# Streams of 416 columns with carried convolution history, in a five-stream decoder layer

## What was changed

Five streams of 416 columns each (52 times 8). Rows of `hy` lose the 4 columns of history in front, so that they lie 416 bf16 elements apart, as do the rows of `big` and `qp` (before 422, 418 and 422). The first stream, which drops its 16 meta columns after the mixer, starts its moving rows at column 0, 8 or 16. The mixer no longer multiplies the last columns of the stream before: the last 3 columns of `B_x` (`CARB`) and the last 2 of `A_c * A_x` (`CARZ`) are copied by VectorE from stream to stream, the former into PSUM ahead of the product, which begins at column 32 of its bank. The ring has 11 slots instead of 10; `fp` 14 buffers instead of 15, `qp` 4 instead of 5. The first four input loads go to the queues as SP, Pool, Pool, Pool (before Pool, Pool, Pool, SP), the parameters' load follows the first of them, and what is worked out from the parameters comes after the first weights. All numbers of the tables of nominal times are new (not shown).

```diff
-SIZES = [418, 418, 416, 414, 414]
+SIZES = [416, 416, 416, 416, 416]
-NM = 418
-HW = NM + 4
+NM = 416
 FW = NM + 4
-NW = 10
+PO = 32
+NW = 11
-NF = 15
-NQ = 5
+NF = 14
+NQ = 4
-TAIL_A = 278
+TAIL_A = 280
-EARLY = {0: 2, 1: 2}
+EARLY = {0: 2, 1: 3}
...
-        HY = [sb(f"hy{i}", [128, 16 * HW], BF16) for i in range(3)]
+        HY = [sb(f"hy{i}", [128, 16 * NM], BF16) for i in range(3)]
...
-        CARH = sb("CARH", [128, KC, 4], BF16)
+        CARB = sb("CARB", [128, KC, 3], F32)
+        CARZ = sb("CARZ", [128, KC, 2], F32)
-        QP = sb("qp", [128, NQ, FW], BF16)
+        QP = sb("qp", [128, NQ, NM], BF16)
...
-            if halo:
-                cp(hbf[s][:, :, 0:4], CARH[:, :, :], 32, ["CARH"], [R_h(k, s) for k in range(KC)])
             for kc in range(KC):
-                stt(hbf[s][:, kc, 4 + o:4 + n], xs_view(st, kc, o, n), pcol(gvi, kc), rv[0:m],
+                stt(hbf[s][:, kc, o:n], xs_view(st, kc, o, n), pcol(gvi, kc), rv[0:m],
                     ALU.mult, ALU.mult, m, [R_xs(st, kc), rv, "par"], [R_h(kc, s)])
-            if halo and not st.last:
-                cp(CARH[:, :, :], hbf[s][:, :, n:n + 4], 32, [R_h(k, s) for k in range(KC)], ["CARH"])
...
-            for i, a in enumerate(((0, 2 + o), (2 + o, 4 + o))[h]):
+            za = max(0, o - 8)
+            for i, (a, po) in enumerate((((0, PO), (za, 0)), ((za, 0), (o, 0)))[h]):
                 ps = newp()
-                mm_split(ps[0:4 + n - a], 4 + n - a, [wv(w, (i * KC + k) * 128, 128) for k in range(KC)],
-                         [hbf[s][:, k, a:4 + n] for k in range(KC)], [R_h(k, s) for k in range(KC)], w, ps,
+                mm_split(ps[po:po + n - a], n - a, [wv(w, (i * KC + k) * 128, 128) for k in range(KC)],
+                         [hbf[s][:, k, a:n] for k in range(KC)], [R_h(k, s) for k in range(KC)], w, ps,
                          4 if j == 0 else 1, ("ma", st.i) if h == i else None)
...
+            cp(pbx[PO - 3:PO], CARB[:, j, :], 3, [("CARB", j)], [pbx])
+            if not st.last:
+                cp(CARB[:, j, :], pbx[PO + n - 3:PO + n], 3, [pbx], [("CARB", j)])
             for k in range(3):
-                stt(cb[0:q1], pbx[1 + k:1 + k + q1], pcol(9 + k, j), cb[0:q1], ALU.mult, ALU.add, q1,
+                stt(cb[0:q1], pbx[PO - 3 + k:PO - 3 + k + q1], pcol(9 + k, j), cb[0:q1], ALU.mult, ALU.add, q1,
                     [pbx, cb] + DP, [cb])
...
-            tt(z[o:n + 2], pax[0:m + 2], z[o:n + 2], ALU.mult, m + 2, [pax, z], [z])
+            tt(z[za + 2:n + 2], pax[0:n - za], z[za + 2:n + 2], ALU.mult, n - za, [pax, z], [z])
+            if not o:
+                cp(z[0:2], CARZ[:, j, :], 2, [("CARZ", j)], [z])
+            if not st.last:
+                cp(CARZ[:, j, :], z[n:n + 2], 2, [z], [("CARZ", j)])
...
-        first(-999.0, load_x, STREAMS[0], ["pool", "pool", "pool", "sp"], [])
+        first(-999.0, load_x, STREAMS[0], ["sp", "pool", "pool", "pool"], [])
```

More of the change, by code:

```diff
@@ L252, in _nominal @@
     return list(zip(STARTS[g], ENDS[g], LOADS[g]))
-CLASSES = {"first": (0, -600.21),
-           "load": (0, 496.87),
-           "out": (0, 21.01),
-           "post": (1, 123.84),
-           "pre": (1, 76.5),
-           "weights": (2, -152.73),
-           "work": (0, 128.39)}
+CLASSES = {"first": (0, -106.93),
+           "load": (0, 103.1),
+           "out": (0, 5.27),
+           "post": (1, -19.21),
+           "pre": (1, -32.86),
+           "weights": (2, 9.8),
+           "work": (0, 44.63)}
 def _fm(w, cols):
@@ L302 @@
 BEGIN = 1.1
+BEGIN_POOL = 2.6
 DMA_RATE = 20e3
@@ L446, in finalize @@
         t_free = {e: BEGIN for e in self.ENGS}
+        t_free["pool"] = BEGIN_POOL
         line = sorted((o for o in ops if o.line), key=lambda o: (-o.prio, -o.idx))
@@ L676, in build_program @@
         sems = {n: ctx.enter_context(nc.semaphore(n)) for n in semnames}
-        hbf = [HY[s][:, 0:KC * HW].rearrange("p (k t) -> p k t", k=KC) for s in range(3)]
-        mgbf = [HY[s][:, KC * HW:2 * KC * HW].rearrange("p (k t) -> p k t", k=KC) for s in range(3)]
+        hbf = [HY[s][:, 0:KC * NM].rearrange("p (k t) -> p k t", k=KC) for s in range(3)]
+        mgbf = [HY[s][:, KC * NM:2 * KC * NM].rearrange("p (k t) -> p k t", k=KC) for s in range(3)]
         y32 = [HY[s][:, :].bitcast(F32).rearrange("p (k t) -> p k t", k=KC) for s in range(3)]
@@ L720, in fn @@
                 return ins
-            dur = nk * (n / 2400.0 + 0.0026)
+            dur = nk * (n / 2400.0 + 0.0018)
             return S.op("pe", fn, reads, writes, dur, prio=prio)
@@ L761, in cp @@
                         0.155 + n / 960.0, prio=prio)
-        S.prio = -1000.0
-        S.dma("sp", lambda e: e.dma_start(out=par[:, :], in_=par_d[:, :]), [], ["par"], 70e3)
-        S.prio = 0.0
         S.op("dve", lambda e: e.memset(ones[:, :], 1.0 / D), [], ["ones"], 0.1)
         S.op("dve", lambda e: e.memset(CAR[:, :], 0.0), [], [("CAR", j) for j in range(KC)], 0.1)
-        S.op("dve", lambda e: e.memset(CARH[:, :, :], 0.0), [], ["CARH"], 0.1)
+        S.op("dve", lambda e: e.memset(CARB[:, :, :], 0.0), [], [("CARB", j) for j in range(KC)], 0.1)
         S.op("dve", lambda e: e.memset(cst[:, 0:1], EPS), [], ["cst"], 0.1)
@@ L771, in build_program @@
         act(cst[:, 2:3], cst[:, 0:1], AF.Ln, 1, ["cst"], ["warm"])
-        ts(dpar[:, 0:8], par[:, 14 * 8:15 * 8], 0.5, None, ALU.mult, None, 8, ["par"], ["dpar0"])
-        ts(dpar[:, 8:16], par[:, 15 * 8:16 * 8], 0.5, None, ALU.mult, None, 8, ["par"], ["dpar1"])
-        act(dpar[:, 16:24], par[:, 16 * 8:17 * 8], AF.Exp, 8, ["par"], ["dpar2"], scale=-1.0)
-        ts(dpar[:, 16:24], dpar[:, 16:24], 1.0, None, ALU.add, None, 8, ["dpar2"], ["dpar2"])
-        act(dpar[:, 16:24], dpar[:, 16:24], AF.Ln, 8, ["dpar2"], ["dpar2"])
-        ts(dpar[:, 16:24], dpar[:, 16:24], -RG_C, None, ALU.mult, None, 8, ["dpar2"], ["dpar2"])
-        ts(dpar[:, 24:32], par[:, 1 * 8:2 * 8], 0.5, None, ALU.mult, None, 8, ["par"], ["dpar3"])
-        ts(dpar[:, 32:40], par[:, 5 * 8:6 * 8], 0.5, None, ALU.mult, None, 8, ["par"], ["dpar4"])
-        ts(dpar[:, 40:48], dpar[:, 16:24], 0.5, None, ALU.mult, None, 8, ["dpar2"], ["dpar5"])
-        ts(dpar[:, 48:56], par[:, 3 * 8:4 * 8], 0.5, None, ALU.mult, None, 8, ["par"], ["dpar6"])
         DP = ["par", "dpar6", "dpar0", "dpar1", "dpar2", "dpar3", "dpar4", "dpar5", "cst"]
@@ L814, in load_x @@
                 dst = XS[st.s][:, k0 * st.n:(k0 + step) * st.n]
+                if st.i == 0 and k0 == step:
+                    S.dma("sp", lambda e: e.dma_start(out=par[:, :], in_=par_d[:, :]), [], ["par"], 70e3)
                 S.dma(eng[k0 // step % len(eng)], lambda e, dst=dst, src=src: e.dma_start(out=dst, in_=src), after,
@@ L828, in keep_warm, with pre_norm @@
             kept.clear()
-        def pre_norm(st, gvi, o, halo):
+        def pre_norm(st, gvi, o):
             s, n = st.s, st.n
@@ L975, in gu @@
             else:
-                rhs = [hbf[s][:, k, 4 + o:4 + st.n] for k in range(KC)]
+                rhs = [hbf[s][:, k, o:st.n] for k in range(KC)]
                 rd = [R_h(k, s) for k in range(KC)]
@@ L1025, in ma @@
             turn = ("turn", st.i, j % 2)
-            act(cb[0:n], pbx[4:4 + n], AF.Identity, n, [pbx, turn] + DP, [cb], scale=pcol(12, j), bias=pcol(13, j), psum=True)
-            act(z[o:n + 2], pac[0:m + 2], AF.Identity, m + 2, [pac], [z], psum=True)
+            act(cb[0:n], pbx[PO:PO + n], AF.Identity, n, [pbx, turn] + DP, [cb], scale=pcol(12, j), bias=pcol(13, j), psum=True)
+            za = max(0, o - 8)
+            act(z[za + 2:n + 2], pac[0:n - za], AF.Identity, n - za, [pac], [z], psum=True)
+            cp(pbx[PO - 3:PO], CARB[:, j, :], 3, [("CARB", j)], [pbx])
+            if not st.last:
+                cp(CARB[:, j, :], pbx[PO + n - 3:PO + n], 3, [pbx], [("CARB", j)])
             for k in range(3):
-                stt(cb[0:q1], pbx[1 + k:1 + k + q1], pcol(9 + k, j), cb[0:q1], ALU.mult, ALU.add, q1,
+                stt(cb[0:q1], pbx[PO - 3 + k:PO - 3 + k + q1], pcol(9 + k, j), cb[0:q1], ALU.mult, ALU.add, q1,
                     [pbx, cb] + DP, [cb])
@@ L1044, in ma @@
             if st.last:
-                cp(SO[:, j, 64:80], pbx[4 + q1:4 + n], 16, [pbx, "stT"], [("SO", j)])
-                cp(SO[:, j, 98:101], pbx[4 + q1 - 3:4 + q1], 3, [pbx, "stT"], [("SO", j)])
+                cp(SO[:, j, 64:80], pbx[PO + q1:PO + n], 16, [pbx, "stT"], [("SO", j)])
+                cp(SO[:, j, 98:101], pbx[PO + q1 - 3:PO + q1], 3, [pbx, "stT"], [("SO", j)])
                 cp(SO[:, j, 16:32], z[2 + q1:2 + n], 16, [z, "stT"], [("SO", j)])
@@ L1076, in mg @@
                 mm_group(pg[0:m], m, [wv(w, (bb * KC + k) * 128, 128) for k in range(KC)],
-                         [hbf[s][:, k, 4 + o:4 + n] for k in range(KC)],
+                         [hbf[s][:, k, o:n] for k in range(KC)],
                          [R_h(k, s) for k in range(KC)] + [w], [pg])
@@ L1087, in mo @@
```

(21 more changed lines are left out.)

## The program it belongs to

```python
# one layer, D_MODEL = 1024, D_FF = 2816, 16 meta tokens + 2048 prompt tokens per sequence
x = x + 0.5 * rmsnorm(swiglu(rmsnorm(x, g1), w_gate1, w_up1, w_down1), g1_post)
u = rmsnorm(x, g_mix) @ w_in            # columns: A_b | A_c | A_x | B_x | B_gate | g_A | g_B
conv_a = dwconv3(A_c * A_x)             # token t needs t, t-1, t-2
y_a = (A_b * conv_a) @ w_out_a
conv_b = dwconv4(B_x) + b               # token t needs t .. t-3
y_b = (gelu(B_gate) * rglru(conv_b)) @ w_out_b      # a scan along the tokens
x = x + rmsnorm((sigmoid(g_A) * y_a + sigmoid(g_B) * y_b) @ w_o, g_mix_post)
x = x + 0.5 * rmsnorm(swiglu(rmsnorm(x, g2), w_gate2, w_up2, w_down2), g2_post)
# y_prompt drops the 16 meta tokens; the last conv rows and the scan's state are outputs too
```

## The kernel as it stood

| what | value |
|---|---|
| median of 3 runs | 1547.79 us |
| the profiled execution's own time | 1543.06 us |
| its span in the trace, slowest core | 1541.5 us |
| TensorE (PE) busy | 1523.3 us, 99%, 8811 matmuls |
| VectorE (DVE) busy | 792.8 us, 51% |
| ScalarE (ACT) busy | 752.7 us, 49% |
| chain that ended last | PE 93%, DMA 3%, DVE 1%, ACT 1%, issue 1% |
| mean granted clock of the eight cores | 0.996 to 0.998 |

### One profiled run, no edit

How to read it: one execution, slowest core, us unless ns; L and a number is a source line. 1 busy time by engine, 2 the same in 40 slices (tenths; PEclk the granted TensorE clock), 3 DMA queues, 4 the chain that set the end, 5 groups by cost and what they waited for, 6 DMA issues and landing times.

```text
span 1541.5 us, 26792 instructions; the slowest of 8 cores (1537.2 to 1541.5 us)
## 1 busy us (share of the span) xinstructions
PE 1523.3 (99%) x8811; PEld 848.6 (55%) x8811; DVE 792.8 (51%) x1437; ACT 752.7 (49%) x1287; POOL 233.4 (15%) x439
## 2 busy tenths in 40 slices
PE   8999999999999999999999999999999999999998
PEld 4555555555555555555555555555555555555556
DVE  6422008888676657623401661036756787744114
ACT  4311136599956677414313541246666578452124
POOL 4010011010111111011101111121112111211110
PEclk9999999999999999999999999999999999999999
DMA  9899566878776677779687886666667555655553
GB/s 189 196 195 210 152 165 176 193 148 210 179 186 168 172 202 169 210 178 215 151 212 174 278 267 176 180 198 194 162 210 236 169 182 172 223 182 182 174 192 144
DMA packets 79031, 291.71 MB, mean 189 GB/s; under 512 B 8816, under 2 KB 8944, under 8 KB 78896
## 3 DMA queue, kind: packets, MB, share of 16 engines
q0 software_dynamic: 61616, 224.40, 59.7%
q1 hardware_dynamic: 17280, 65.59, 11.0%
HBM read 291.05 MB, written 61.30 MB: 229 GB/s over the span
## 4 chain that ended last, share of the span: by engine, by line
PE 93%; DMA 3%; DVE 1%; issue 1%; ACT 1%; DVEq 0%; ACTq 0%; POOLq 0%; SPq 0%
PE P L718 93%; DMA wring<-wsc 1%; DMA wsc<-wring 1%; DVE hy L750 1%; DMA wring<-wall 1%; DMA xs<-xin 0%; ACT fp L732 0%; DVE fp L750 0%; DVE fp L736 0%; ACT qp L732 0%; DVE big L736 0%; ACT L732 0%; DVE xs L760 0%; DVEq L1267 0%; DVE hy L736 0%
## 5 line engine op out<-in xcount | busy, mean ns | idle before, releaser
L718 PE MATMUL P<-hy,wring 128*128 128x414 bf16 (+6 forms) x6080 | 1093.8, 338 | 4.7 <-DMA wring<-wsc 1.7
L718 PEld LDWEIGHTS P<-hy,wring 128*128 128x128 bf16 x6080 | 588.7, 97 | 483.3 <-issue 9.6
L732 ACT ACTIVATE fp<-P 128x414 f32<-128x414 f32 (+5 forms) x522 | 263.7, 515 | 603.2 <-PE P L718 581.4
L718 PE MATMUL P<-big,wring 128*128 128x414 bf16 (+5 forms) x2510 | 442.6, 330 | 0.7 <-DMA wring<-wsc 0.6
L736 DVE TENSOR_TENSOR big<-P,fp 128x414 bf16<-128x414 f32 (+3 forms) x260 | 151.0, 586 | 431.3 <-PE P L718 417.7
L718 PEld LDWEIGHTS P<-big,wring 128*128 128x128 bf16 x2510 | 240.0, 97 | 183.9 <-issue 1.4
L794 POOL DMA_DIRECT2D wring<-wsc x300 | 158.4, 528 | 816.4 <-PE P L718 788.3
L736 DVE TENSOR_TENSOR fp<-fp 128x414 f32<-128x414 f32 (+4 forms) x211 | 120.0, 571 | 146.4 <-ACT fp L732 140.0
L732 ACT ACT_TABLE_LOAD x113 | 145.0, 1283 | 49.3 <-PE P L718 41.8
L794 POOL DMA_DIRECT2D wring<-wall x121 | 64.6, 536 | 445.7 <-PE P L718 412.7
L750 DVE SCALAR_TENSOR_TENSOR fp<-P,par_sb,fp 128x418 f32<-128x418 f32 (+3 forms) x120 | 76.3, 642 | 14.3 <-ACT fp L732 7.2
(11 more groups left out here) (48 smaller groups left out, 421.0 us busy)
## 6 DMA issues: line engine op xcount, KB each, us to landing
wring<-wsc POOLq DMA_DIRECT2D x300, 512.0 KB, 4.9
wring<-wall POOLq DMA_DIRECT2D x115, 512.0 KB, 8.5
wsc<-wring SPq DMA_DIRECT2D x100, 512.0 KB, 7.7
xs<-xin SPq DMA_DIRECT2D x4, 828.0 KB, 8.9
xs<-xin POOLq DMA_DIRECT2D x7, 418.0 KB, 15.1
yout<-big SPq DMA_DIRECT2D x2, 836.0 KB, 9.8
xs<-xin POOLq DMA_DIRECT2D x2, 832.0 KB, 38.3
yout<-big SPq DMA_DIRECT2D x2, 832.0 KB, 7.3
```

The costliest lines, as they stand in the source:

```text
L718: ins = e.matmul(o, ev(lhs_list[k]), ev(rhs_list[k]), start=(start and k == 0), stop=(stop and k == nk - 1))
L732: return S.op("act", lambda e: e.activation(out=ev(out), in_=ev(in_), func=func, **kw), reads, writes, dur, tbl=TBL.get(func), prio=prio)
```

## On the chip

Run time stayed within half a per cent, down by 0.44%.

The changed kernel takes 1541.46 us (median) beside 1548.03 us of the kernel before; the ratio is 0.9956, with a 95% interval from 0.9945 to 0.9968. It is faster, by a little over half of the forecast gain. (Ratios and means here leave out executions in which the cores of one die ran at a lower clock than the others.)

The account below looks back on a forecast made before the run. The prediction took TensorE to bound the kernel nearly everywhere, busy 1523.3 of 1541.5 us; 12 us from cheaper matmuls, with columns worth less than 1 us and copies off the path, led to 1536 us, range 1521 to 1546 us.

Parts of the forecast that it names:

- forecast gain: Whole kernel: 12 us likeliest from cheaper matmuls, to 1536 us; chance of faster by over 0.2% was 0.82.
- two sums: Moving columns of all matmuls: about 3,546,000 before and 3,544,000 after, at 2.4 GHz less than 1 us.
- the extra depends on the address: Matmuls of 416 columns: eight from `hy` took 1.40 us, eight from `big` 1.42 us, their rows beginning differently.
- the matmul term: All 8560 matmuls: time beyond their columns falls by 1.4 ns each, 12 us in all.
- half: Share of the 2.7 ns extra per 414-column matmul taken as likeliest to be won: 1.4 ns.
- this reading: 24 matmuls on the constant ones, always one address: 55.8 ns each for 53.3 of columns, so some 2.5 ns stay.
- the opposite bound: All matmuls: if all of the extra came from the address, 8560 matmuls would give back about 23 us.
- The idle time: TensorE busy 1523.3 of 1541.5 us: new tables and eleventh slot can win only from 18 us, mostly at start and end.
- the history copies: Mixer: about 150 VectorE copies of 2 or 3 columns; VectorE busy 202 of 300 us, so off the path.
- The other side: Mixer: 4 us of waiting in each of five streams, no gain per matmul, 1568 us; chance of slower 0.08.

## Review

### Why the prediction was right in direction and range, and its gain nearly twice too large

The measured gain is 6.6 us by the medians (ratio 0.9956) and has two parts. Over 47 executions of the kernel before and 16 of the changed one, the time is a sum of three terms: the mean of the eight cores' spans, what the slowest core stands above that mean, and what lies beyond the span (us). By the means of these executions the gain is 5.8 us.

| kernel | mean span of the cores | excess of the slowest | beyond the span | time, us |
|---|---|---|---|---|
| before | 1541.0 | 4.3 | 1.5 | 1546.8 |
| changed | 1537.1 | 2.3 | 1.6 | 1541.0 |
| changed, old spacing of rows | 1539.4 | 2.7 | 1.5 | 1543.6 |
| changed, all rows 418 apart | 1544.7 | 2.6 | 1.6 | 1548.8 |
| before, rows aligned | 1539.35 | 5.9 | 1.5 | 1546.8 |

**The main cause is the cost of a matmul beyond its columns: it falls from 2.97 to 2.52 ns on every core, 3.7 us over some 8200 matmuls, because a row costs 6.0 columns extra where all rows begin on a multiple of 16 bytes, while the rows of the kernel before, whose starts go round through 0, 4, 8 and 12 bytes past one, cost 7.1 on average.** The mean span of the cores falls by 3.9 us: fewer columns give another 0.6 us, and waits take about as much back (those of over 300 ns cost a core 2.8 us on average in the profile before and 3.8 us in the one after). Putting the old spacing back, with order and sizes kept, took the mean span from 1537.1 to 1539.4 us, the time from 1541.0 to 1543.6 us and the cost beyond the columns to 2.76 ns. The rest of the way to 2.97 ns was not moved by itself; by the starts of the matmuls it goes with the lengths and, in the mixer, with the starts: at the same spacing of 422 elements, rows of 418 columns cost (4.5 + 4.1 + 4.2 + 16.1) / 4 = 7.2 columns extra, rows of 416 some 6.0. Where all rows begin on a multiple, the length makes no difference: 6.0 columns for 414, 416 and 418.

**The second part is the slowest core: its excess over the mean falls from 4.3 to 2.3 us.** It goes with the rest of the change (order of the instructions, ring of weight slots, buffers, queues), not with the rows: it is 2.2 to 2.7 us in all four sets of executions with the new order as it stands, whatever the rows, and 3.9 to 5.9 us in those with the old. In the old order some cores wait for weights that land late. With the new order as it stands, weights land earlier before their first use (median of a core 4.1 to 5.1 instead of 3.3 to 3.9 us). Whether the eleventh slot, the new tables or another part of the change does this stays open: delaying each reload by one slot more made the kernel 11% slower, too strong a dose to tell.

Point by point:

- That TensorE bounds the kernel and that the columns hardly change was right: by the traces they are 1554 fewer, 0.6 us. (The forecast's two sums leave out the 141 matmuls with the constant ones as weights, which changes nothing here.)
- That the extra depends on the address was right, shown by moving the rows with order and sizes kept.
- **The step that failed is the size of the matmul term: "half" of the 2.7 ns of 414-column rows, 1.4 ns times 8560, 12 us. It measured 0.45 ns, 3.7 us.** The number was in the rows: 24 matmuls on the constant ones, always the same address, cost 2.5 ns extra, and they could not lose it by alignment. With that as what stays, a 414-column matmul could give back 2.7 - 2.5 = 0.2 ns, and the average of all matmuls, 2.97 ns by their starts in the same trace, 0.47 ns: 2 to 4 us in all. The forecast set this reading against the opposite bound and split the difference, where the reading was a measurement and the bound none.
- A second error worked against the first. The idle time was read from one core of one execution, whose span of 1541.5 us lies nearly 5 us under the 1546.3 us that a time of 1547.8 us implies (1.5 us lie beyond the span). The forecast gave the new order and ring nothing; the 2.0 us that go with them lie in executions that this profile does not show. Without them the prediction's miss would have been 2 us larger: that part of its closeness is luck.
- That the history copies (128 more instructions on VectorE) stay off the path was right: TensorE stands for 0.2 of the mixer's 300 us. The other side, waits of 4 us in each stream's mixer, did not come.

The Trainium skill, "TensorE: Matmul & The Clock Gate", section "Back-to-back issue gap", gives N / 2.4 + 2.5 ns as the gap of an isolated warm matmul of N columns, and says that for a stream of weight loads and matmuls it is too long at large N. The traces agree with the formula and not with that reservation, where all rows are aligned: 175.85 ns for 416 columns in 328 matmuls in a row, 175.0 for 414, 55.8 for 128. Rows at unaligned starts cost between 4.1 and 16.1 columns extra here.

### What to carry to other kernels

Where TensorE is busy throughout, space moving rows by a multiple of 16 bytes, and price it from a stretch whose rows are all aligned already, or that reads the same address each time: here only what lay above its 2.5 ns was won (0.45 of 2.97 ns). Mind that the time of a program on eight cores is that of its slowest core: read the spans of all cores over several executions, since a profile can be one of the better ones. A faster engine alone may move the mean and not the time: with aligned rows in the old order, the mean of the cores fell by 1.7 us and the time stayed (ratio 1.0000 [0.9985, 1.0015]), with the slowest core 5.9 instead of 4.3 us above the mean. That last difference is within the scatter of ten executions, so whether aligned rows alone win a little time is not shown.

### What was not expected

- The extra of an unaligned row is no simple count of 16-byte pieces. `hy` rows of 416 columns, spaced 422, cost 5.9 to 6.1 columns at all four starts; rows of the same length spaced 418 cost 4.1, 4.4, 14.9 and 12.3. Single rows of such a cycle, those that begin on the multiple among them, are cheaper (4.1) than rows where all are aligned (6.0), but these cycles average 6.0 to 8.9.
- The row before matters with the row itself. With all rows of the new order 418 apart, a 416-column row that begins at 8 and is followed by one at 12 cost 14.9 columns extra after a row at 4, and 4.0 after a row at 8 or 12; a row at 12 after a row at 8 cost 12.1 to 12.6 whatever row followed.
- Equal starts can do what aligned ones do. In the mixer of the old order with rows 424 apart, rows of 418 columns cost 6.0 columns extra at 8 after 8 and 5.6 at 12 after 12, and rows of 420 cost 5.7 at 8 after 8; but 420 at 12 cost 12.7 and 422 at 8 cost 12.3. A spacing by a multiple of 16 bytes gives equal starts; how far the start itself must be a multiple was not tried.
- The ring of weights has little to spare: reloads delayed until one more slot was read out made the kernel 11% slower (1.1143), with 128 us of waits for weights on the slowest core.
